# Moving half of the second batch's output product behind the first expert scores, and making the first queries in two halves

### Which function is being tuned?

```python
x = x + mixed @ w_out                       # mixed: retention heads and window attention
h = rmsnorm(x, g_ffn)                       # x is "x1" from here
q = (h @ w_query).reshape(B, S, 8, 2, 128)  # 8 heads, 2 halves of a product key
sc = einsum('bshpc,pkc->bshpk', q, sub_keys)          # 128 scores per half
top_s, top_i = top_k(sc, 16)
best_s, pos = top_k(top_s[..., 0, :, None] + top_s[..., 1, None, :], 16)
expert = ...                                 # 16 experts of 16384 per head and token
a = einsum('td,thkd->thk', h, emb_u[expert])
x = x + einsum('thk,thkd->td', gelu(a) * softmax(best_s), emb_v[expert])
x = x + sigmoid(rmsnorm(x) @ w_gate) * (p @ w_ple)
```

### What was edited?

In `mixer`, PE now makes one chunk of batch 1's output product, turns `x1` of batch 0, makes the second chunk, and leaves the last two chunks (`range(2, HC)`) to `experts`. Only batch 0's square, mean square and root are taken there. The round 0 queries are made as two products of 128 columns (`p` = 0 and 1, into two PSUM banks); the first is made in `mixer`, the second in `experts`.

In `experts`, PE makes half of the second query product, turns the first queries, makes the other half, multiplies the first scores, turns the second queries, multiplies the second scores, and then makes the two chunks left over. `x1` of batch 1, its turning, its squares and its root follow behind: DVE adds the residual after the first eight indices of `route(0)`, and scales the turned `x1` and inverts the mean square before `decode(0)`. PE's product of round 2 waits for these. The slots are handed out in another order: four fresh ones, then the four of the output weights, which wait for batch 1's output product (`output_full`), then the five of the query weights.

```diff
@@ helpers now shared by both programs
+def output_product(pe, psum, w, mT, chunks, b):
+    for k in chunks:
+        for n in range(2):
+            pe.wait_ge(w.landed[U_O + n + (0 if k >= HC else 2)], 16)
+        last = batch_product(pe, output_bank(psum, b), mT[:, :, batch(b)],
+                             lambda panel, h: w.place[U_O + panel + 2 - 2 * h], (k,), (HC, HC - 1))
+    return last
+def residual_batch(dve, psum, shared, b):
+    dve.wait_ge(shared.output_full, b + 1)
+    dve.tensor_tensor(shared.x1[:, b, :], output_bank(psum, b)[:, 0:QW], shared.own[:, b, :], ALU.add)\
+       .then_inc(shared.x1_done, 1)
+def square_batch(act, shared, b, scratch):
+    act.wait_ge(shared.x1_done, b + 1)
+    act.activation(scratch, shared.x1[:, b, :], ACT.Square, scale=float(D) ** -0.5, accum_out=shared.sq2[:, b:b + 1])\
+       .then_inc(shared.sq2_done, 1)
+def mean_square_batch(pe, bank, shared, b):
+    pe.wait_ge(shared.sq2_done, b + 1)
+    pe.matmul(bank[:, b:b + 1], shared.fold[:, :], shared.sq2[:, b:b + 1], start=True, stop=True).then_inc(shared.ms2_full, 1)
+def inverse_batch(dve, bank, shared, b, chain):
+    dve.wait_ge(shared.ms2_full, b + 1)
+    chain.step(dve.tensor_scalar(shared.ms2[:, b:b + 1], bank[:, b:b + 1], EPS, None, ALU.add))
+    chain.settle()
+    dve.reciprocal(shared.inv2[:, b:b + 1], shared.ms2[:, b:b + 1]).then_inc(shared.inv2_done, 1)
+def root_batch(act, shared, b):
+    act.wait_ge(shared.inv2_done, b + 1)
+    return act.activation(shared.rstd2[:, b:b + 1], shared.inv2[:, b:b + 1], ACT.Sqrt)
+FIRST_Q = (6, 7)
+def first_queries(pe, psum, w, ownT, p, chunks):
+    return batch_product(pe, psum[FIRST_Q[p]], ownT[:, :, batch(0)], query_unit(w, 0), chunks, (0, KC - 1),
+                         slice(p * P, (p + 1) * P))
@@ mixer, PE
-            output(range(HC), (0,)).then_inc(output_full, 1)
-            output(range(2), (1,))
-            pe.wait_ge(x1_done, 1)
-            turn_batch(pe, X1T, x1[:, 0, :], ident).then_inc(x1T_full, 1)
-            output(range(2, HC), (1,)).then_inc(output_full, 1)
+            output(range(HC), (0,)).then_inc(shared.output_full, 1)
+            output((0,), (1,))
+            pe.wait_ge(shared.x1_done, 1)
+            turn_batch(pe, X1T, x1[:, 0, :], ident).then_inc(shared.x1T_full, 1)
+            output((1,), (1,))
             for n in range(2 * QH):
                 pe.wait_ge(w.landed[U_WQ + n], 16)
-            pe.wait_ge(x1T_done, 1)
-            batch_product(pe, query_bank(psum, 0), ownT[:, :, batch(0)], query_unit(w, 0), range(HC), (0, KC - 1))
-            pe.wait_ge(sq2_done, BATCHES)
+            pe.wait_ge(shared.x1T_done, 1)
+            first_queries(pe, psum, w, ownT, 0, range(HC))
             pe.wait_ge(tables_made, 2)
+            mean_square_batch(pe, MS2, shared, 0)
+            first_queries(pe, psum, w, ownT, 0, range(HC, KC))
             pe.wait_ge(late_landed, ALL_LATE)
-            pe.matmul(MS2[:, 0:BATCHES], fold[:, :], sq2[:, :], start=True, stop=True).then_inc(ms2_full, 1)
-            batch_product(pe, query_bank(psum, 0), ownT[:, :, batch(0)], query_unit(w, 0), range(HC, KC), (0, KC - 1))
@@ mixer, ACT (DVE likewise keeps batch 0 alone)
-            for b, scratch in enumerate((mixS, ret_sq)):
...
-            act.wait_ge(inv2_done, 1)
-            act.activation(shared.rstd2[:, :], inv2[:, :], ACT.Sqrt)
+            square_batch(act, shared, 0, mixS[:, :, :].rearrange("p h d -> p (h d)"))
+            root_batch(act, shared, 0)
@@ experts
-        rows = w.free + [sb(f"rows{i}", [P, 2 * D])[:, :] for i in range(ROWS - len(w.free + w.free_late))] + w.free_late
+        fresh = [sb(f"rows{i}", [P, 2 * D])[:, :] for i in range(ROWS - len(w.free + w.free_late))]
+        rows = fresh + w.free + w.free_late
@@ experts, POOL
+                if j == len(fresh):
+                    pool.wait_ge(shared.output_full, BATCHES)
                 if j == ROWS - len(w.free_late):
-                    pool.wait_ge(panel_full, ROUNDS - 1)
+                    pool.wait_ge(panel_full, ROUNDS)
@@ experts, PE
-            turn_first_queries()
-            first_scores()
+            first_queries(pe, psum, w, ownT, 1, range(HC))
+            turn_first(0)
+            first_queries(pe, psum, w, ownT, 1, range(HC, KC)).then_inc(panel_full, 1)
+            first_scores(0)
+            turn_first(1)
+            first_scores(1)
+            output_product(pe, psum, w, shared.mT, range(2, HC), 1).then_inc(shared.output_full, 1)
             copy(0)
-            turn_batch(pe, X1T, x1[:, 1, :], ident).then_inc(x1T_full, 1)
             for r in range(1, ROUNDS):
                 b, g = divmod(r, QH)
                 if r == QH:
-                    pe.wait_ge(x1T_done, 1)
+                    pe.wait_ge(shared.x1_done, BATCHES)
+                    turn_batch(pe, X1T, x1[:, 1, :], ident).then_inc(shared.x1T_full, 1)
+                    mean_square_batch(pe, MS2, shared, 1)
+                    pe.wait_ge(shared.x1T_done, BATCHES)
+                    pe.wait_ge(sc_read, 1)
@@ experts, ACT
-            keep_first_queries()
+            keep_first(0)
+            act.wait_ge(panel_full, 1)
+            keep_first(1)
             norm(0)
+            square_batch(act, shared, 1, h2[1][:, 0:QW])
+            root_batch(act, shared, 1).then_inc(rstd2_done, 1)
+            act.wait_ge(rstd2_done, 1)
             act.preload_act_table(ACT.Exp)
@@ experts, DVE, route(0)
+                else:
+                    keep_first_turned(0)
+                    for p in range(2):
+                        dve.wait_ge(sc_full, p + 1)
+                        chain.step(dve.max(top_s[:, p, first], values[p]))
+                        if p == 0:
+                            keep_first_turned(1)
+                        chain.settle()
+                        chain.step(dve.max_index(top_i[:, p, first], top_s[:, p, first], values[p]))
...
                 if r == 0:
-                    dve.wait_ge(x1T_full, 1)
-                    keep_turned_batch(dve, ownT[:, :, batch(1)], X1T, gcol[:, 1, :]).then_inc(x1T_done, 1)
+                    residual_batch(dve, psum, shared, 1)
...
+                if r == 0:
+                    dve.wait_ge(shared.x1T_full, BATCHES)
+                    keep_turned_batch(dve, ownT[:, :, batch(1)], X1T, gcol[:, 1, :]).then_inc(shared.x1T_done, 1)
+                    inverse_batch(dve, MS2, shared, 1, chain)
                 decode(r)
```

More of the change, by code:

```diff
@@ L373, in mixer @@
         state = later(HH, P)
-        ret, ret_sq = later(HH, HD), later(HH, HD)
+        ret = later(HH, HD)
         silu = sb("silu", [P, HH, HD])
@@ L546, in output @@
                 for k in chunks:
-                    for n in range(2):
-                        pe.wait_ge(w.landed[U_O + n + (0 if k >= HC else 2)], 16)
                     for b in batches:
-                        last = batch_product(pe, OUTPUT[b], mT[:, :, batch(b)], lambda panel, h: w.place[U_O + panel + 2 - 2 * h],
-                                             (k,), (HC, HC - 1))
+                        last = output_product(pe, psum, w, mT, (k,), b)
                 return last
@@ L919, in _ @@
                .then_inc(mixR_done, 1)
[L922 to L924 removed]
             dve.wait_ge(late_landed, ALL_LATE)
[L927 to L934 removed]
+            residual_batch(dve, psum, shared, 0)
+            dve.wait_ge(shared.x1T_full, 1)
+            keep_turned_batch(dve, ownT[:, :, batch(0)], X1T, gcol[:, 1, :]).then_inc(shared.x1T_done, 1)
+            inverse_batch(dve, MS2, shared, 0, chain)
 def experts(nc, sem, psum, w, shared, uv, out):
@@ L978, in experts @@
         PIECES = ((slice(0, QW),), (slice(0, 192), slice(192, QW)))
-        x1_copied, x1T_full, x1T_done = (sem(n) for n in ("x1_copied", "second_x1T_full", "second_x1T_done"))
+        x1_copied = sem("x1_copied")
         panel_full, q_kept, qT_full, qT_done, sc_full, sc_read = (
@@ L1034, in _, with turn_first, first_scores @@
         def _(pe):
-            def turn_first_queries():
-                for p in range(2):
-                    pe.wait_ge(q_kept, p + 1)
-                    pe.transpose(FIRST_QT[p][:, 0:P], q_sb[:, p * P:(p + 1) * P], ident[:, :]).then_inc(qT_full, 1)
-            def first_scores():
-                for p in range(2):
-                    pe.wait_ge(qT_done, p + 1)
-                    pe.matmul(FIRST_SCORES[p][:, 0:KEYS], qT[:, p, :], keys[:, p, :], start=True, stop=True).then_inc(sc_full, 1)
+            def turn_first(p):
+                pe.wait_ge(q_kept, p + 1)
+                pe.transpose(FIRST_QT[p][:, 0:P], q_sb[:, p * P:(p + 1) * P], ident[:, :]).then_inc(qT_full, 1)
+            def first_scores(p):
+                pe.wait_ge(qT_done, p + 1)
+                pe.matmul(FIRST_SCORES[p][:, 0:KEYS], qT[:, p, :], keys[:, p, :], start=True, stop=True).then_inc(sc_full, 1)
             def turn_queries(r):
@@ L1152, in _, with keep_first @@
         def _(act):
-            def keep_first_queries():
```

(36 more changed lines are left out.)

41 lines of the change are left out of this document (14 added, 27 removed).

### Where does the old version spend its time?

How to read it: one execution, slowest core, us unless ns; L and a number is a source line. 1 busy time by engine, 2 the same in 40 slices (tenths; PEclk the granted TensorE clock), 3 DMA queues, 4 the chain that set the end, 5 groups by cost and what they waited for, 6 DMA issues and landing times.

```text
span 316.3 us, 4765 instructions; the slowest of 8 cores (313.3 to 316.3 us)
## 1 busy us (share of the span) xinstructions
PE 204.5 (65%) x1836; PEld 109.2 (35%) x1836; DVE 192.8 (61%) x534; ACT 78.3 (25%) x175; POOL 87.7 (28%) x79
## 2 busy tenths in 40 slices
PE   8999999999997940554316645045935333246985
PEld 3688786888554720111101412011400000002334
DVE  3475796710327878875888566986467454545462
ACT  3484317542114222101121212022420000000033
POOL 0000040500002763485205454123248433300000
PEclk9999999999999985555555755557775555556999
DMA  6999999999999999999999999999999999999940
GB/s 129 317 337 300 326 331 340 340 340 349 325 342 339 315 319 328 342 338 342 342 336 350 331 336 331 315 338 346 349 329 334 320 344 340 339 333 326 340 155 19
DMA packets 16150, 100.04 MB, mean 316 GB/s; under 512 B 2432, under 2 KB 3456, under 8 KB 4608
## 3 DMA queue, kind: packets, MB, share of 16 engines
q0 software_dynamic: 9504, 67.11, 63.2%
q1 hardware_dynamic: 6624, 32.63, 31.5%
HBM read 99.48 MB, written 0.26 MB: 315 GB/s over the span
## 4 chain that ended last, share of the span: by engine, by line
DMA 39%; DVE 11%; PE 9%; issue 5%; ACT 3%; POOL 2%; POOLq 0%; DVEq 0%; ACTq 0%
DMA w_raw<-uv,idx 28%; DMA w_raw<-uv,row_idx 11%; PE bank L264 5%; PE bank L1141 2%; POOL w_raw L1023 2%; DVE w_raw L1335 1%; DVE rows L1335 1%; DVE few_hit L1293 1%; ACT gelu L1214 1%; ACT L1182 1%; DVE diag L1343 1%; PE bank L1068 1%; POOL w_raw L1030 1%; PE bank L1077 1%; DVE top_i L1272 0%
## 5 line engine op out<-in xcount | busy, mean ns | idle before, releaser
L1141 PE MATMUL bank<-w_raw,diag 128*32 128x256 f32 x352 | 43.6, 584 | 83.5 <-DVE diag L1343 83.0
L1023 POOL DMA_INDIRECT w_raw<-uv,idx x42 | 50.2, 1195 | 73.3 <-PE bank L1141 61.3
L1335 DVE SCALAR_TENSOR_TENSOR w_raw<-w_raw,h 128x1024 f32<-128x1024 f32 x44 | 53.7, 1221 | 22.2 <-DMA w_raw<-uv,idx 21.6
L1141 PEld LDWEIGHTS bank<-w_raw,diag 128*32 128x32 f32 x352 | 8.6, 134 | 115.3 <-DVE diag L1343 114.2
L1214 ACT ACTIVATE gelu<-dots 128x1 f32<-128x1 f32 x64 | 13.0, 203 | 128.4 <-DVE w_raw L1335 87.8
L1343 DVE TENSOR_SCALAR diag<-fold,gelu,gate 128x32 f32<-128x32 f32 x64 | 25.3, 396 | 24.0 <-ACT gelu L1214 23.9
L1141 PE MATMUL bank<-rows,diag 128*32 128x256 f32 x160 | 19.1, 563 | 20.0 <-DVE diag L1343 20.0
L1335 DVE SCALAR_TENSOR_TENSOR rows<-rows,h 128x1024 f32<-128x1024 f32 x20 | 24.5, 1223 | 11.3 <-DMA rows<-uv,idx 11.3
L1023 POOL DMA_INDIRECT rows<-uv,idx x20 | 24.1, 1202 | 21.1 <-PE bank L1141 18.7
L482 PE MATMUL bank<-w_hi,hT 128*128 128x512 f32 x64 | 17.9, 391 | 0.2 <-ACT w_hi L183 0.2
L216 PE MATMUL bank<-w_hi,hT 128*128 128x512 f32 (+1 forms) x48 | 17.1, 370 | 0.1
(11 more groups left out here) (223 smaller groups left out, 327.6 us busy)
## 6 DMA issues: line engine op xcount, KB each, us to landing
w_raw<-wts SPq DMA_DIRECT2D x19, 1024.0 KB, 20.5
over_tokens<-wts SPq DMA_DIRECT2D x4, 1024.0 KB, 18.7
over_hi<-wts SPq DMA_DIRECT2D x2, 1024.0 KB, 15.6
space<-xT_win SPq DMA_DIRECT2D x2, 512.0 KB, 7.1
w_raw<-wts SPq DMA_DIRECT2D x2, 512.0 KB, 9.8
space<-xT_win SPq DMA_DIRECT2D x1, 1024.0 KB, 13.3
kq<-wts SPq DMA_DIRECT2D x1, 1024.0 KB, 10.4
over_lo<-wts SPq DMA_DIRECT2D x1, 1024.0 KB, 20.7
```

What stands on the lines that cost most here:

```text
L1023: pool.indirect_dma_start(rows[j % ROWS], None, uv, bass.IndirectOffsetOnAxis(idx[:, j:j + 1], 0))\
L1141: last = pe.matmul(Y[b][quarter(q), 0:QW], diag[j % 4][:, :], rows[j % ROWS][:, at:at + QW], start=first, stop=last_step)
L1335: dve.scalar_tensor_tensor(out=u, in0=u, scalar=1.0, in1=h2[j // BATCH_STEPS][:, :], op0=ALU.mult, op1=ALU.mult, accum_out=dots[:, j:j + 1 ...
```

### What were the times without the change?

| | |
|---|---|
| time, median of 3 runs | 319.03 us (318.54 to 319.08) |
| the profiled execution's own time | 318.14 us |
| its span, slowest core (core 6) | 316.3 us; the cores span 313.3 to 316.3 us |
| PE busy | 204.5 us, 65% |
| DVE busy | 192.8 us, 61% |
| POOL busy | 87.7 us, 28% |
| ACT busy | 78.3 us, 25% |
| moved by DMA | 100.04 MB, mean 316 GB/s |

### Faster or slower?

New time over old: 1.0045, so close to no change.

The changed kernel takes 319.98 us (median of 12 runs), the kernel before 318.75 us beside it; the ratio is 1.0045, with a 95% interval of 1.0025 to 1.0064. The time lies in the stated range, but "no difference that can be measured" was wrong: it is slower by 1.2 to 1.4 us.

What follows compares the result with a forecast made beforehand. The prediction took full DMA queues to bound the kernel: last landing 306.8 us, changed by 0 to -0.1, plus closing 9.5, 1.84 outside the span and 0.9 to the median gave 318.9 us; range 317.8 to 320.6 us.

Steps and rivals of the forecast that it cites:

- What bounds the kernel: Whole span: DMA engines full for nearly 300 us, so the amount of data sets the end, not the compute order.
- hand-over from weights to gathers: Where weight loads give way to first gathers: the only place a late issue can cost; DMA share 1.00 on core 6.
- closing stage: The stretch behind the last gather's landing, with almost no transfer: 9.5 us, untouched by the change.
- End of the mixer: Last steps of `mixer`: half products of 0.98 us instead of 1.91 let `experts` begin at about 93.65, 2.0 us earlier.
- second half of the queries: In `experts`, from its start to the first gather: 5.3 us against 3.57 before, leaving the first gather 0.3 us earlier.
- stall of 1.07 us: PE stall in the round 1 product of the profile before, without a named releaser; allowed for as coming again.
- Rival 4: Such a stall ahead of the first scores: first gather 0.7 us later, 319.8 us; chance 0.08.
- price of short matmuls: Query products of 128 columns on PE: 30 ns an instruction, by a row of the same form in `copy(0)`.
- rival 2: Short query matmuls cost as much as long ones: first gather 3.6 us later, 321.5 us; chance 0.06.
- What the earlier gather is worth: At the first gathers: nothing on core 6, about 0.1 us on cores with a DMA gap.
- gate of the ninth gather: Ninth gather waits for the panels: out 1.9 us later, at 114.7 instead of 112.77, covered by eight queued gathers.
- Rival 3: The ninth gather's late issue starves the DMA on a core: one to two us, 320.3 us; chance 0.09.

Runs made afterwards that it cites:

- before_shift4: Kernel before with PE's instruction stream shifted 28 pairs by short idle warm-up matmuls spread over four column groups; ratio 1.0022 (0.9980 to 1.0065) to the kernel before.
- after_shift4: Changed kernel with PE's instruction stream shifted 28 pairs by short idle warm-up matmuls spread over four column groups; ratio 0.9967 (0.9940 to 0.9994) to the kernel before.
- before_late_b: Kernel before with five idle 256-column matmuls on PE ahead of turning the first queries, second measurement; ratio 1.0049 (1.0026 to 1.0073) to the kernel before.
- halves_alone: Kernel before with only the first queries split in halves across the programs, output and norm work kept in the mixer; ratio 1.0021 (0.9997 to 1.0045).
- after_again: The changed kernel itself, unaltered, measured again on another chip against the kernel before; ratio 1.0042 (1.0024 to 1.0061).

### Why was the prediction wrong?

- **What bounds the kernel: right.** The DMA sets the end, the closing stage stayed at 9.5 us, and the hand-over from weights to gathers is the place where a delay costs.
- **End of the mixer: the step that failed.** The prediction let the root be done at 93.1, the second part run from 92.4 to 93.4, and `experts` begin 2.0 us earlier. The prices were right (1.08 us for x32 against 0.98; root done at 93.12 on core 7), but the second part was taken to run through. In its place the runs show a pause of 0.41 to 1.78 us at a fixed place in PE's instruction stream. Where no pause is left, `experts` begins 6.31 us behind the first residual in the kernel before and 4.24 in the changed one (`before_shift4`, `after_shift4`), 2.07 us earlier and so as predicted. With the pauses it is 6.9 and 5.7 us in the mean, only 1.2 us earlier.
- **What that left.** The second half of the queries, now in `experts`, costs there what was foreseen: 5.49 us from the start of `experts` to the first gather on core 4 (93.73 to 99.22), where 5.3 were predicted and 3.57 stood before. Cores 0 and 7, whose clock fell, take 7.0 us. So a gain of 1.2 us stands against a cost of 1.9 us, or 3.5 on those two: the first gather comes 1.1 us later in the mean. Without the pause the whole chain is 0.15 us shorter than before (9.73 against 9.88), where 0.3 were predicted.
- **The reading behind it.** I worked the step out on core 6, the slowest of that one execution, and core 6 was one of the three that had no pause at that place. The traces of the other five held it. I took core 6 for the core that ends last; in the changed kernel it ended first, at 313.8 us, and core 7 last. The stall of 1.07 us that the prediction did carry along is the next place of the same kind, 126 pairs on. Rival 4 (chance 0.08, 319.8 us) put such a stall ahead of the first scores. Its time is close to what was measured and its kind is right, but it gave 0.7 us for the first gather and left the place to chance, where it could have been counted.
- **The number.** The time lies inside the stated range because the range had been stretched over the slower rivals; the forecast by itself, 318.3 to 319.5 us and no measurable difference, missed.
- **The price of short matmuls: right.** 34 ns an instruction (1.08 us / 32), near the 30 of the row; rival 2 fell.
- **What the earlier gather is worth: wrong for later.** On core 6 the share from 98 to 107 us was 1.00, but on the other seven it was already under 1, so nothing there hides a delay: 1.5 us of it cost 1.6 us (`before_late_b`). Gathers 0.6 to 1.0 us earlier were worth 0 to 0.5 us by the mean spans, more than the 0 to 0.1 foreseen if it is more at all.
- **The gate of the ninth gather: its price was missed, its cover was right.** Without pauses it goes out 24.8 to 25.1 us behind the first residual on cores 4 to 7 with the shift and the change, 21.9 to 22.4 with the shift alone, so about 2.7 us later instead of 1.9. On cores 4 to 7 of the changed kernel, where DVE waits for "remote", it is 10 to 15 us later than before, which the prediction had no term for. The DMA share from 107 to 125 us is 0.97 to 1.00 on all cores after. Rival 3 fell.

### What carries over to other kernels?

Where PE streams many short matmuls while the DMA queues are full, look for pauses that end with "issue" and count the instructions from one to the next. Then ask whether the work on the path to the next deadline lies before or behind the next such place. Here speeding up the work ahead of it gained little, moving work behind it cost in full, and idle instructions far ahead of it, where PE has time, took it off the path; their number matters, since 28 pairs did so and 50 put the next place on it. Read a hand-over on every core, not on the slowest alone, and take a gap that the rows already show as a sign that no delay there is hidden.

### What did the runs show of the hardware that was not expected?

- PE pauses with no releaser at places 126 or 127 pairs of a weight load and a matmul apart: behind 105 and 231 pairs before, 104 and 230 in the changed kernel, 105 and 232 in `halves_alone`. The pauses are up to 2.43 us long.
- The pauses come in a few sizes: 0.41, 0.69, 0.96, 1.23, 1.51 and 1.78 us in the changed kernel, steps of some 0.27 us.
- After a pause of 1.78 us at this place the granted clock fell from 1.00 to 0.50 for about 3 us, on three cores of three (0 and 7, and core 4 in `after_again`); after 1.51 us there it did not, on four of four. It is no matter of the pause's length alone: in `halves_alone` it fell after 1.35 and 1.62 us.
- Short matmuls of 32 columns of weights took 115 ns for each shown instruction in one column group (x30 in 3.46 us) and 36 ns spread over four (x30 in 1.07 us), both at a granted clock of 1.00.
- What passes between the DMA of an instruction packet (92.5 to 93.0 us) and PE's restart (95.05 us) the profile doesn't show, nor when the packet was asked for. That it is asked for only when PE enters the stretch before it would fit the pauses, but was not tested by itself.
